# RMSNorm of each token group placed between projection and attention work, in a hybrid decoder layer on eight cores

## The chip, the cores and the metric

One Trainium2 chip, eight cores, one batch element per core. All cores run the same program on their own data and never exchange any. The metric is the device time in microseconds (us) of the slowest core for one execution.

## The reference

One decoder layer over x of 8 x 2048 x 1024, with 256 memory tokens per batch element. Three of its RMSNorms over the model width matter here: the one ahead of the combined input projection, the one ahead of cross-attention, the one ahead of the feed-forward block.

```python
h = rms_norm(x, norm_mix)
q_a, k_a, v_a, q_r, f_r, i_r, g_r = split(h @ w_in)
att = rms_norm(sliding_window_sink_attention(rotary(q_a), rotary(k_a), v_a, sinks))
rec = rms_norm_per_head(hgrn2_chunkwise(q_r, f_r, i_r)) * silu(g_r)
x = x + concat(att, rec) @ w_out
hq = rms_norm(x, norm_xattn)
x = x + cross_attention(hq @ w_xq, rms_norm(mem) @ w_xkv) @ w_xo
hf = rms_norm(x, norm_ffn)
gate, up = split(hf @ w_gate_up)
x = x + (silu(gate) * up) @ w_down
y = rms_norm(x, norm_final)
```

Here rms_norm(x, g) = x * rsqrt(mean(x*x) + 1e-6) * g.

## The kernel before

Everything is kept transposed: the 1024 features lie in 8 chunks of 128 partitions, the 2048 tokens run along the free dimension in NGRP = 4 groups of G = 512. X (float32) is the residual stream, HT (bfloat16) its normalised copy, BIG (bfloat16) holds in turn the memory input, the mixer output (MIX), the cross-attention output (XO) and the hidden layer (HID). PS0 to PS6 are seven banks of PSUM of 128 x 512 float32. SF and SB are 128 x 512 work tiles, float32 and bfloat16.

Weights come as units of 128 x 1024 through RING, a ring of eight slots. `w_release(upto)` lets GpSimd's queue start the load of as many further units as slots were given up; each load still waits by semaphore until TensorE's last reading matmul of its slot is done.

The program is written as straight code. Each engine runs its instructions in the order in which the Python emits them; `Ctx.op` adds a semaphore wait for every operand that another engine writes or still reads. There is no scheduler: the order in the source is the order on each engine.

`norm_T` (line 328) normalises one group. Per feature chunk ScalarE squares X into SB6 or SB7 in turn, and TensorE multiplies the square by a matrix of ones and adds it up in PS6 (below: the sum matmuls). ScalarE then makes the reciprocal root from PS6 with Ln and Exp into SF7 (`rsqrt_from`, line 288). VectorE then makes the eight HT chunks by `vstt` (line 279): X times gain times SF7. The stages in order:

- The normalised memory is projected to cross-attention keys and values.
- Four `norm_T` in a row (line 368) normalise all groups into HT.
- Sliding-window attention in 16 blocks of 128 tokens (line 497). Each token group needs "pieces": `swa_tables` (sine and cosine on VectorE and ScalarE), five `swa_proj` and one `swa_v`. Those of group 0 run first; those of group g + 1 are taken in the first three blocks of group g, behind `swa_tail_b`: three at block 0 of the group, two at blocks 1 and 2 each.
- The gated recurrence (lines 516 to 656), which reads HT of all groups.
- The output projection: `proj_add` (line 661) for eight units m, for each all four groups: eight matmuls, then VectorE adds the bank to X (line 269).
- Four `norm_T` (line 677), then cross-attention per head (line 684), which starts with the projection XQ of all groups.
- The cross-attention output projection (line 711), again eight `proj_add`, and four `norm_T` (line 732).
- The feed-forward block in three parts. In its last part (line 756) the down projection runs group by group instead of unit by unit, and `final_norm` of group g - 1 (line 717; as `norm_T`, but written into X and sent out) follows the matmuls of group g.

Of the kernel before, what the change touches and what calls it, by code (L numbers as in the profile page):

```python
# [9 lines left out]
ALU = mybir.AluOpType  # L10
# [3 lines left out]
G = 512  # L14
NGRP = 4
# [12 lines left out]
U_WO = 38  # L28
U_XQ = 46
U_XO = 54  # L30
# [146 lines left out]
def build(dbg=None, stop=None):  # L177
# [14 lines left out]
    X = nc.alloc_sbuf_tensor("X", [128, 8, S], F32)  # L192
    HT = nc.alloc_sbuf_tensor("HT", [128, 8, S], BF16)
# [21 lines left out]
    PS = [nc.alloc_psum_tensor("PS%d" % i, [128, G], F32) for i in range(7)]  # L215
# [9 lines left out]
    def psk(i):  # L225
        return ("ps", i)

    def sfk(i):
        return ("sf", i)

    def sbk(i):
        return ("sb", i)
# [5 lines left out]
    def w_pump():  # L238
        while WS.issued < min(NU, WS.rel + NS):
            u = WS.issued  # L240
            sl = u % NS
            ncol = _unit_cols(u)
            C.dma("pool", "ring%d" % sl, RING[:, sl, 0:ncol], wu[u, :, 0:ncol], writes=[("ring", sl)])
            WS.issued += 1

    def w_slot(u):
        assert u < WS.issued and u >= WS.rel, (u, WS.issued, WS.rel)
        return RING[:, u % NS, :], ("ring", u % NS)

    def w_release(upto):  # L250
        if upto > WS.rel:
            WS.rel = upto
        w_pump()

    def mm(out, lhsT, rhs, start, stop, reads, writes, inc=None):
        if inc is None:
            inc = stop
        return C.op("pe", lambda e: e.matmul(out, lhsT=lhsT, rhs=rhs, start=start, stop=stop),  # L258
                    reads=reads, writes=writes, inc=inc)

    def act(out, in_, func, reads, writes, scale=1.0, bias=0.0):
        return C.op("act", lambda e: e.activation(out=out, in_=in_, func=func, scale=scale, bias=bias),  # L262
                    reads=reads, writes=writes)
# [4 lines left out]
    def vtt(out, in0, in1, op, reads, writes, eng="dve"):  # L268
        return C.op(eng, lambda e: e.tensor_tensor(out=out, in0=in0, in1=in1, op=op), reads=reads, writes=writes)  # L269
# [18 lines left out]
    def rsqrt_from(ps_ap, pskey, sf_i, ncol, inv_n):  # L288
        r = SF[sf_i][:, 0:ncol]
        act(r, ps_ap, AF.Ln, [pskey], [sfk(sf_i)], scale=inv_n, bias=EPS)  # L290
        act(r, r, AF.Exp, [sfk(sf_i)], [sfk(sf_i)], scale=-0.5)
        return r
# [12 lines left out]
    try:  # L305
# [22 lines left out]
        def norm_T(src, srckey, gcol, dst, dstkey, t0, ncol, gi):  # L328
            ss = PS[6][:, 0:ncol]
            for c in range(8):  # L330
                sq = SB[6 + (c % 2)][:, 0:ncol]
                act(sq, src[:, c, t0:t0 + ncol], AF.Square, [srckey(c, gi)], [sbk(6 + (c % 2))])
                mm(ss, ONES, sq, c == 0, c == 7, [sbk(6 + (c % 2)), "CB"], [psk(6)])
            r = rsqrt_from(ss, psk(6), 7, ncol, 1.0 / DM)
            for c in range(8):
                vstt(dst[:, c, t0:t0 + ncol], src[:, c, t0:t0 + ncol], PRM[:, gcol + c:gcol + c + 1], r,
                     ALU.mult, ALU.mult, [srckey(c, gi), sfk(7), "PRM"], [dstkey(c, gi)])

        xkey = lambda c, g: ("X", c, g)
        hkey = lambda c, g: ("HT", c, g)  # L340
# [5 lines left out]
        for m in range(8):  # L346
            sl, sk = w_slot(U_XK + m)
            pb = m % 2
# [5 lines left out]
        for hf in range(2):  # L354
            for tt in range(2):
                pb = 2 + tt
                for c in range(8):
                    sl, sk = w_slot(U_XV + hf * 4 + c // 2)
# [6 lines left out]
        tap("xv", XV[:, :, :], [128, 2, DM], xvkeys, BF16)  # L365
        stage("xv")

        for g in range(NGRP):
            norm_T(X, xkey, 0, HT, hkey, g * G, G, g)
        tap("ht", HT[:, :, :], [128, 8, S], [hkey(c, g) for c in range(8) for g in range(NGRP)], BF16)  # L370
        stage("ht")

        MIX = BIG
        mixkey = lambda c, g: ("MIX", c, g)
# [17 lines left out]
        def swa_tables(g, bi):  # L392
            t0 = g * G
            ci, si = COSb[bi], SINb[bi]
            posi = SF[2][:, :].bitcast(I32)
            C.dma("sp", "pos", posi, pos[:, t0:t0 + G], writes=[sfk(2)])
            vcopy(SF[3][:, :], posi, [sfk(2)], [sfk(3)])
            vts(SF[3][:, :], SF[3][:, :], PRM[:, 56:57], None, ALU.mult, None, [sfk(3), "PRM"], [sfk(3)])
            ni = SF[2][:, :].bitcast(I32)
            vcopy(ni, SF[3][:, :], [sfk(3)], [sfk(2)])  # L400
            vcopy(SF[4][:, :], ni, [sfk(2)], [sfk(4)])
            vtt(SF[4][:, :], SF[3][:, :], SF[4][:, :], ALU.subtract, [sfk(3), sfk(4)], [sfk(4)])
            act(SF[si][:, :], SF[4][:, :], AF.Sin, [sfk(4), "PRM"], [sfk(si)], scale=PRM[:, 57:58])
            vts(SF[3][:, :], SF[3][:, :], 0.25, None, ALU.add, None, [sfk(3)], [sfk(3)])
            vcopy(ni, SF[3][:, :], [sfk(3)], [sfk(2)])
            vcopy(SF[4][:, :], ni, [sfk(2)], [sfk(4)])
            vtt(SF[4][:, :], SF[3][:, :], SF[4][:, :], ALU.subtract, [sfk(3), sfk(4)], [sfk(4)])
            act(SF[ci][:, :], SF[4][:, :], AF.Sin, [sfk(4)], [sfk(ci)], scale=TWO_PI)

        def swa_proj(g, bi, i):  # L410
            t0 = g * G
            ci, si = COSb[bi], SINb[bi]
            proj_T(U_QA + i, 2, g)
            acopy(SB[7][:, :], PS[2][:, :], [psk(2)], [sbk(7)])
            mm(PS[3][:, :], PSW, SB[7][:, :], True, True, [sbk(7), "CB"], [psk(3)])
            vtt(SF[2][:, :], PS[2][:, :], SF[ci][:, :], ALU.mult, [psk(2), sfk(ci)], [sfk(2)])
            vtt(SF[3][:, :], PS[3][:, :], SF[si][:, :], ALU.mult, [psk(3), sfk(si)], [sfk(3)])
            if i < 4:
                vtt(QAb[bi][:, i, :], SF[2][:, :], SF[3][:, :], ALU.add, [sfk(2), sfk(3)], [qakey(bi, i)])
            else:  # L420
                vtt(KA[:, t0:t0 + G], SF[2][:, :], SF[3][:, :], ALU.add, [sfk(2), sfk(3)], [("KA", g)])

        def swa_v(g):
            t0 = g * G
            sl, sk = w_slot(U_VA)
            for tt in range(4):
                for c in range(8):
                    mm(PS[2][:, tt * 128:(tt + 1) * 128], HT[:, c, t0 + tt * 128:t0 + (tt + 1) * 128],
                       sl[:, c * 128:(c + 1) * 128], c == 0, c == 7, [sk, hkey(c, g)], [psk(2)])
            acopy(VA[:, 4 * g:4 * g + 4, :].rearrange("p a b -> p (a b)"), PS[2][:, :], [psk(2)], [("VA", g)])  # L430
# [55 lines left out]

        def swa_pieces(g):
            bi = g % 2
            return [lambda: swa_tables(g, bi)] + [(lambda i=i: swa_proj(g, bi, i)) for i in range(5)] + [lambda: swa_v(g)]

        for f in swa_pieces(0):
            f()
# [4 lines left out]
        for n in range(16):  # L497
            g, j = divmod(n, 4)
# [162 lines left out]
        def proj_add(u, m, src, srckeyf, nk, pbase):  # L661
            sl, sk = w_slot(u)
            for g in range(NGRP):
                pb = pbase + (g % 2)
                for c in range(nk):
                    mm(PS[pb][:, :], sl[:, c * 128:(c + 1) * 128], src[:, c, g * G:(g + 1) * G], c == 0, c == nk - 1,
                       [sk, srckeyf(c, g)], [psk(pb)])
                vtt(X[:, m, g * G:(g + 1) * G], PS[pb][:, :], X[:, m, g * G:(g + 1) * G], ALU.add,
                    [psk(pb), xkey(m, g)], [xkey(m, g)])

        for m in range(8):
            proj_add(U_WO + m, m, MIX, mixkey, 8, 2 * (m % 2))
            w_release(U_WO + m + 1)
        tap("x1", X[:, :, :], [128, 8, S], [xkey(c, g) for c in range(8) for g in range(NGRP)])
        stage("x1")

        for g in range(NGRP):
            norm_T(X, xkey, 8, HT, hkey, g * G, G, g)
        XO = BIG
        xokey = lambda c, g: ("XO", c, g)  # L680
        C.alias([("XQ", dc, g) for dc in range(2) for g in range(NGRP)],
# [2 lines left out]
        for h in range(4):  # L684
            for dc in range(2):
                u = U_XQ + 2 * h + dc
                sl, sk = w_slot(u)
                for g in range(NGRP):
                    pb = g % 2
# [3 lines left out]
            for g in range(NGRP):  # L693
                t0 = g * G
                for kt in range(2):
                    pb = 2 + kt
# [8 lines left out]
                for dc in range(2):  # L705
                    pb = 5 + dc
# [1 line left out]
                        mm(PS[pb][:, :], XV[:, kt, h * 256 + dc * 128:h * 256 + (dc + 1) * 128], SB[kt][:, :], kt == 0, kt == 1,  # L708
                           xvkeys + [sbk(kt)], [psk(pb)])
                    vtt(XO[:, 2 * h + dc, t0:t0 + G], PS[pb][:, :], SF[0][:, :], ALU.mult, [psk(pb), sfk(0)], [xokey(2 * h + dc, g)])  # L710
        for m in range(8):
            proj_add(U_XO + m, m, XO, xokey, 8, 2 * (m % 2))
            w_release(U_XO + m + 1)
        tap("x2", X[:, :, :], [128, 8, S], [xkey(c, g) for c in range(8) for g in range(NGRP)])
        stage("x2")

# [12 lines left out]
                    C.dma("sp", "out", yv[:, c - 3:c + 1, t0:t0 + G], X[:, c - 3:c + 1, t0:t0 + G],  # L729
                          reads=[xkey(cc, g) for cc in range(c - 3, c + 1)])  # L730

        for g in range(NGRP):
            norm_T(X, xkey, 24, HT, hkey, g * G, G, g)
        HID = BIG
        hidkey = lambda c, g: ("HID", c, g)
        C.alias([hidkey(c, g) for c in range(8) for g in range(NGRP)], [xokey(c, g) for c in range(8) for g in range(NGRP)])
# [1 line left out]
        for t, J in enumerate(THIRDS):  # L738
# [16 lines left out]
            else:  # L755
                for g in range(NGRP):
                    for m in range(8):
                        sl, sk = w_slot(u + m)
                        pb = 4 + (m % 2)
# [157 lines left out]
```

How the kernel before makes its waits and increments, by code:

```python
    def _wait(self, es, need):  # L99
        for sid, (sem, val) in need.items():
            if sid.startswith("d_"):
                val = self.dsem[sid[2:]][1]
            if es.seen.get(sid, 0) >= val:
                continue
            if sid == es.name and es.name == "pe":
                continue
            if sid == es.name and es.pending and val > es.count:
                raise RuntimeError("wait on own pending instruction")
            es.eng.wait_ge(sem, val)
            es.seen[sid] = val
# [10 lines left out]
    def op(self, engname, fn, reads=(), writes=(), inc=True):  # L121
        inc = True
        psr = [k for k in reads if isinstance(k, tuple) and k[0] == "ps"]
        if psr:
            reads = [k for k in reads if k not in psr]
            writes = list(writes) + psr
        es = self.E[engname]
        self._wait(es, self._deps(reads, writes))
        ins = fn(es.eng)
        if inc:
            es.count += 1
            ins.then_inc(es.sem, 1)
            tok = (es.name, es.sem, es.count)
            es.pending = False
        else:
# [41 lines left out]
def build(dbg=None, stop=None):  # L177
# [589 lines left out]
                final_norm(NGRP - 1)  # L767
                u += 8
                w_release(u)
        assert u == NU
    except _Stop:
        pass
    for nm in ("out", "dbg"):
        if nm in C.dsem:
            d = C.dsem[nm]
            nc.sync.wait_ge(d[0], d[1])
    return nc, dbg_out
```

## Time and profile before

| what | us |
|---|---|
| runs before: median of 2 | 1485.14 |
| lowest and highest of these | 1452.93 and 1517.36 |
| the profiled execution, its own time | 1464.04 |
| span of its slowest core (core 7), first to last instruction | 1463.0 |
| span of its fastest core (core 3) | 1448.0 |

Times in the rows are microseconds from the start of core 7's span. A row of the timeline gives start, length, engine, source line, operation, destination and sources, shapes, how many were merged, and in brackets the idle time of that engine just before and what ended it. PE is TensorE's matmuls, PEld its weight loads, DVE VectorE, ACT ScalarE, POOL GpSimd, SP SyncE. The granted clock is the share of TensorE's full 2.4 GHz; 0.50 is 1.2 GHz.

### The profile page before, as it was taken

The page shows a single profiled execution, that of the slowest core. Times are in us where ns is not written, and L with a number is a line of the kernel's source. Part 1 is how long each engine was busy: PE and PEld are TensorE (multiplying, and loading weights), DVE is VectorE, ACT ScalarE, POOL GpSimd, SP SyncE. Part 2 cuts the span into 40 slices and gives each one's busy share as a digit, 9 for nine tenths or more (in the row PEclk, how much of TensorE's full clock was granted, in tenths as well). Part 3 has the DMA queues.
Part 4 walks back from the last instruction along what each step waited for, and adds up shares of the span by engine and source line. Part 5 has one row for each costly group of instructions (what it writes and reads, how often), then busy time and mean ns, then how long its engine had stood idle before and what let it go on. Part 6 is the DMA issues. An engine that isn't in the chain of part 4 may idle for free.

```text
span 1463.0 us, 16323 instructions; the slowest of 8 cores (1448.0 to 1463.0 us)
## 1 busy us (share of the span) xinstructions
PE 1117.3 (76%) x5186; PEld 491.6 (34%) x5186; DVE 546.6 (37%) x904; ACT 498.9 (34%) x920; POOL 146.7 (10%) x199
## 2 busy tenths in 40 slices
PE   2545545454677776777979989799999999999975
PEld 1212122121333333333423334234444444444421
DVE  1074444433455555553353124442233123321344
ACT  2253444445455555553054550431100110011032
POOL 1100000000232322221000000000000001000000
PEclk9757676665766667666869999789999999999986
DMA  9900000110001010202201112112222222221114
GB/s 224 211 10 8 1 7 1 22 29 0 1 7 24 0 30 1 30 1 37 36 15 15 28 17 37 22 15 44 41 39 37 38 32 43 41 43 27 26 64 167
DMA packets 29266, 53.71 MB, mean 37 GB/s; under 512 B 2688, under 2 KB 5888, under 8 KB 29184
## 3 DMA queue, kind: packets, MB, share of 16 engines
q0 software_dynamic: 18864, 33.76, 15.5%
q1 hardware_dynamic: 10320, 18.91, 4.0%
q8 instruction: 45, 0.74, 0.2%
q14 instruction: 37, 0.30, 0.1%
HBM read 78.02 MB, written 8.39 MB: 59 GB/s over the span
## 4 chain that ended last, share of the span: by engine, by line
PE 60%; ACT 16%; DVE 10%; issue 9%; DMA 2%; DVEq 1%; ACTq 0%; SPq 0%; POOL 0%; POOLq 0%
PE PS L258 60%; ACT SF L262 7%; ACT SB L262 5%; DVE S L279 3%; ACT L262 2%; DVE SF L269 2%; DVE SF L541 1%; ACT SB L266 1%; DMA RING<-wu 1%; DVE SB L269 1%; DMA BIG<-memT 1%; DVE X L279 1%; DVE SF L283 1%; DVE BIG L279 1%; DVEq L109 1%
## 5 line engine op out<-in xcount | busy, mean ns | idle before, releaser
L258 PE MATMUL PS<-HT,RING 128*128 128x512 bf16 x2208 | 539.5, 408 | 3.2 <-DVE SF L269 3.2
L258 PEld LDWEIGHTS PS<-HT,RING 128*128 128x128 bf16 x2208 | 227.4, 104 | 289.9 <-issue 83.0
L258 PE MATMUL PS<-BIG,RING 128*128 128x512 bf16 (+1 forms) x1280 | 292.6, 393 | 12.6 <-DVE X L269 9.4
L262 ACT ACTIVATE SF<-PS 128x512 f32<-128x512 f32 (+2 forms) x201 | 114.2, 569 | 410.0 <-PE PS L258 409.7
L258 PE MATMUL PS<-SB,CB 128*128 128x512 bf16 (+3 forms) x330 | 124.6, 482 | 157.0 <-ACT SB L262 104.9
L269 DVE TENSOR_TENSOR BIG<-PS,SF 128x512 bf16<-128x512 f32 x120 | 81.5, 690 | 318.5 <-PE PS L258 318.5
L258 PEld LDWEIGHTS PS<-BIG,RING 128*128 128x128 bf16 x1280 | 130.5, 102 | 173.4 <-issue 60.3
L269 DVE TENSOR_TENSOR X<-PS,X 128x512 f32<-128x512 f32 x160 | 110.5, 691 | 162.4 <-PE PS L258 162.4
L149 POOL DMA_DIRECT2D RING<-wu x130 | 69.0, 535 | 968.4 <-PE PS L258 968.1
L262 ACT ACTIVATE SB<-X 128x512 bf16<-128x512 f32 x128 | 74.1, 621 | 187.4 <-PE PS L258 162.4
L258 PEld LDWEIGHTS PS<-SB,CB 128*128 128x128 bf16 (+1 forms) x330 | 36.5, 121 | 248.2 <-issue 244.2
L269 DVE TENSOR_TENSOR SF<-PS,SF 128x512 f32<-128x512 f32 x72 | 48.5, 690 | 152.6 <-ACT SF L262 116.8
L279 DVE SCALAR_TENSOR_TENSOR HT<-X,PRM,SF 128x512 bf16<-128x512 f32 x96 | 64.7, 746 | 71.2 <-ACT SF L262 71.2
L269 POOL TENSOR_TENSOR SB<-SF 128x512 bf16<-128x512 f32 x48 | 60.7, 1265 | 252.1 <-PE PS L258 134.1
L262 ACT ACT_TABLE_LOAD x42 | 53.9, 1283 | 55.0 <-PE PS L258 31.1
L266 ACT CAST SGB<-S 128x128 bf16<-128x128 f32 x128 | 38.0, 298 | 97.2 <-DVE S L279 97.2
L258 PE MATMUL PS<-SB,SWAX 128*64 128x512 bf16 x62 | 19.1, 626 | 67.8 <-DVE SF L269 64.8
L262 ACT ACTIVATE SB<-PS 128x512 bf16<-128x512 f32 x110 | 60.7, 597 | 13.0 <-PE PS L258 9.7
L258 PE MATMUL PS<-SB 64*128 64x128 bf16 (+1 forms) x256 | 32.2, 263 | 28.9 <-DVE SB L269 25.9
L286 DVE RECIPROCAL SF<-SF 128x512 f32<-128x512 f32 x16 | 53.6, 3353 | 1.6
L262 ACT ACTIVATE SF<-SF 128x512 f32<-128x512 f32 (+2 forms) x85 | 48.2, 567 | 13.1 <-DVE SF L269 5.7
L279 DVE SCALAR_TENSOR_TENSOR BIG<-SF,PRM 128x128 bf16<-128x128 f32 (+1 forms) x80 | 30.2, 427 | 58.7 <-ACT SF L262 56.7
(54 smaller groups left out, 556.9 us busy)
## 6 DMA issues: line engine op xcount, KB each, us to landing
RING<-wu POOLq DMA_DIRECT2D x114, 256.0 KB, 4.4
X<-xT SPq DMA_DIRECT2D x8, 1024.0 KB, 24.0
yT<-X SPq DMA_DIRECT2D x8, 1024.0 KB, 4.5
RING<-wu POOLq DMA_DIRECT2D x16, 224.0 KB, 4.1
BIG<-memT SPq DMA_DIRECT2D x8, 128.0 KB, 9.8
SF<-pos SPq DMA_DIRECT2D x4, 256.0 KB, 2.9
CB<-cst POOLq DMA_DIRECT2D x1, 192.0 KB, 5.4
PRM<-prm SPq DMA_DIRECT2D x1, 32.0 KB, 1.8
```

The lines of the kernel that those rows point to most:

```text
L109: es.eng.wait_ge(sem, val)
L149: es.eng.dma_start(out=out, in_=in_).then_inc(d[0], 16)
L258: return C.op("pe", lambda e: e.matmul(out, lhsT=lhsT, rhs=rhs, start=start, stop=stop), reads=reads, writes=writes, inc=inc)
L262: return C.op("act", lambda e: e.activation(out=out, in_=in_, func=func, scale=scale, bias=bias), reads=reads, writes=writes)
L266: return C.op("act", lambda e: e.copy(out=out, in_=in_), reads=reads, writes=writes)
L269: return C.op(eng, lambda e: e.tensor_tensor(out=out, in0=in0, in1=in1, op=op), reads=reads, writes=writes)
L279: return C.op("dve", lambda e: e.scalar_tensor_tensor(out=out, in0=in0, scalar=scalar, in1=in1, op0=op0, op1=op1), reads=reads, writes=writes)
L283: return C.op(eng, lambda e: e.tensor_copy(out=out, in_=in_), reads=reads, writes=writes)
L286: return C.op("dve", lambda e: e.reciprocal(out=out, in_=in_), reads=reads, writes=writes)
L541: C.op("dve", lambda e: e.tensor_tensor_scan(out=SF[1][:, :], data0=SF[3][:, :], data1=SF[8][:, :], initial=1.0, op0=ALU.mult, op1=ALU.max ...
```

## The change

Three places are reordered; no arithmetic is added or taken away.

1. Ahead of attention only group 0 is normalised. `norm_T` of group g (1 to 3) becomes the start of that group's first piece, ahead of its `swa_tables`.
2. The output projection runs group by group: all eight units for group 0, then for group 1, and so on. After the matmuls of group g (g at least 1) stands `norm_T` of group g - 1, after the last also that of group 3. All eight ring slots are given up together at the end.
3. The cross-attention output projection likewise, with the norm for the feed-forward block.

```diff
-        for g in range(NGRP):
-            norm_T(X, xkey, 0, HT, hkey, g * G, G, g)
+        norm_T(X, xkey, 0, HT, hkey, 0, G, 0)
...
         def swa_pieces(g):
             bi = g % 2
-            return [lambda: swa_tables(g, bi)] + [(lambda i=i: swa_proj(g, bi, i)) for i in range(5)] + [lambda: swa_v(g)]
+            pcs = [lambda: swa_tables(g, bi)] + [(lambda i=i: swa_proj(g, bi, i)) for i in range(5)] + [lambda: swa_v(g)]
+            if g > 0:
+                first = pcs[0]
+                pcs[0] = lambda: (norm_T(X, xkey, 0, HT, hkey, g * G, G, g), first())
+            return pcs
...
-        for m in range(8):
-            proj_add(U_WO + m, m, MIX, mixkey, 8, 2 * (m % 2))
-            w_release(U_WO + m + 1)
+        def proj_add_gouter(u0, src, srckeyf, nk, after_group):
+            for g in range(NGRP):
+                for m in range(8):
+                    sl, sk = w_slot(u0 + m)
+                    pb = 2 * (m % 2) + (g % 2)
+                    for c in range(nk):
+                        mm(PS[pb][:, :], sl[:, c * 128:(c + 1) * 128], src[:, c, g * G:(g + 1) * G], c == 0, c == nk - 1,
+                           [sk, srckeyf(c, g)], [psk(pb)])
+                    vtt(X[:, m, g * G:(g + 1) * G], PS[pb][:, :], X[:, m, g * G:(g + 1) * G], ALU.add,
+                        [psk(pb), xkey(m, g)], [xkey(m, g)])
+                if g >= 1:
+                    after_group(g - 1)
+            after_group(NGRP - 1)
+            w_release(u0 + 8)
+
+        proj_add_gouter(U_WO, MIX, mixkey, 8, lambda g: norm_T(X, xkey, 8, HT, hkey, g * G, G, g))
...
-        for g in range(NGRP):
-            norm_T(X, xkey, 8, HT, hkey, g * G, G, g)
...
-        for m in range(8):
-            proj_add(U_XO + m, m, XO, xokey, 8, 2 * (m % 2))
-            w_release(U_XO + m + 1)
+        proj_add_gouter(U_XO, XO, xokey, 8, lambda g: norm_T(X, xkey, 24, HT, hkey, g * G, G, g))
...
-        for g in range(NGRP):
-            norm_T(X, xkey, 24, HT, hkey, g * G, G, g)
```

ScalarE, end of attention block 0 (the difference, lines with + are new). The first two rows are Ln and Exp of `swa_tail_b`, `SB<-X` are the squares of `norm_T`, and `SF<-SF,PRM` is the first sine of the next group's tables:

```order
 L262 ACTIVATE SF<-PS 128x128
 L262 ACTIVATE SF<-SF 128x128
+L262 ACTIVATE SB<-X 128x512 x8
+L262 ACTIVATE SF<-PS 128x512
+L262 ACTIVATE SF<-SF 128x512
 L262 ACTIVATE SF<-SF,PRM 128x512
 L262 ACTIVATE SF<-SF 128x512
```

The eight squares, Ln and Exp of the next group's norm now stand between the tail of the block and the sines.

VectorE at the same place, before: the division and gains of the block's tail, then the tables (the casts and what follows).

```order
L269 TENSOR_TENSOR SF<-PS,SF 128x512
L279 SCALAR_TENSOR_TENSOR BIG<-SF,PRM 128x128 x4
L283 CAST SF<-SF 128x512
L273 TENSOR_SCALAR SF<-SF,PRM 128x512
L283 CAST SF<-SF 128x512 x2
```

VectorE there, after the change:

```order
L269 TENSOR_TENSOR SF<-PS,SF 128x512
L279 SCALAR_TENSOR_TENSOR BIG<-SF,PRM 128x128 x4
L279 SCALAR_TENSOR_TENSOR HT<-X,PRM,SF 128x512 x8
L283 CAST SF<-SF 128x512
L273 TENSOR_SCALAR SF<-SF,PRM 128x512
L283 CAST SF<-SF 128x512 x2
```

The eight HT instructions of the norm now stand ahead of the tables of the same group.

VectorE from cross-attention's output (`BIG<-PS,SF`) to the first hidden rows of the feed-forward block (the second `BIG<-PS,SF`); `X<-PS,X` are the additions that empty PSUM:

```order
 L269 TENSOR_TENSOR BIG<-PS,SF 128x512 x32
-L269 TENSOR_TENSOR X<-PS,X 128x512 x32
-L279 SCALAR_TENSOR_TENSOR HT<-X,PRM,SF 128x512 x32
+L269 TENSOR_TENSOR X<-PS,X 128x512 x16
+L279 SCALAR_TENSOR_TENSOR HT<-X,PRM,SF 128x512 x8
+L269 TENSOR_TENSOR X<-PS,X 128x512 x8
+L279 SCALAR_TENSOR_TENSOR HT<-X,PRM,SF 128x512 x8
+L269 TENSOR_TENSOR X<-PS,X 128x512 x8
+L279 SCALAR_TENSOR_TENSOR HT<-X,PRM,SF 128x512 x16
 L269 TENSOR_TENSOR BIG<-PS,SF 128x512 x32
```

The HT instructions of groups 0 and 1 now stand ahead of the additions of groups 2 and 3. The output projection has the same pattern.

## Rows read from the trace of the kernel before

**Rows 1.** page, first line and busy time by engine

```profile
span 1463.0 us, 16323 instructions; the slowest of 8 cores (1448.0 to 1463.0 us)
...
PE 1117.3 (76%) x5186; PEld 491.6 (34%) x5186; DVE 546.6 (37%) x904; ACT 498.9 (34%) x920; POOL 146.7 (10%) x199
```

**Rows 2.** page, chain that ended last, shares of the span by engine

```profile
PE 60%; ACT 16%; DVE 10%; issue 9%; DMA 2%; DVEq 1%; ACTq 0%; SPq 0%; POOL 0%; POOLq 0%
```

**Rows 3.** timeline, core 7, norms ahead of attention (start, length, instruction, idle before)

```profile
71.88 0.63 ACT L262 ACTIVATE SF<-SF 128x512 f32<-128x512 f32 x1
...
72.61 5.39 DVE L279 SCALAR_TENSOR_TENSOR HT<-X,PRM,SF 128x512 bf16<-128x512 f32 x8 [40.65 <-ACT SF L262]
...
80.16 5.39 DVE L279 SCALAR_TENSOR_TENSOR HT<-X,PRM,SF 128x512 bf16<-128x512 f32 x8 [2.16 <-ACT SF L262]
...
95.26 5.39 DVE L279 SCALAR_TENSOR_TENSOR HT<-X,PRM,SF 128x512 bf16<-128x512 f32 x8 [2.16 <-ACT SF L262]
100.57 0.42 DVE L283 CAST SF<-SF 128x512 f32<-128x512 int32 x1
```

**Rows 4.** timeline, core 7, attention block 0 and the tables of group 1

```profile
140.82 0.31 ACT L262 ACTIVATE SF<-SF 128x128 f32<-128x128 f32 x1
...
141.24 1.14 DVE L279 SCALAR_TENSOR_TENSOR BIG<-SF,PRM 128x128 bf16<-128x128 f32 x4 [3.61 <-ACT SF L262]
...
142.29 0.42 DVE L283 CAST SF<-SF 128x512 f32<-128x512 int32 x1
...
149.93 0.58 PE L258 MATMUL PS<-SB,CB 128*128 128x512 bf16 x1 [6.76 <-ACT SB L266]
```

**Rows 5.** timeline, core 7, output projection and the norms behind it

```profile
674.77 15.45 PE L258 MATMUL PS<-BIG,RING 128*128 128x512 bf16 x53
...
742.57 0.59 PE L258 MATMUL PS<-SB,CB 128*128 128x512 bf16 x2
...
747.51 0.60 ACT L262 ACTIVATE SF<-PS 128x512 f32<-128x512 f32 x1 [0.82 <-PE PS L258]
...
769.86 2.77 PE L258 MATMUL PS<-HT,RING 128*128 128x512 bf16 x6
770.16 0.60 ACT L262 ACTIVATE SF<-PS 128x512 f32<-128x512 f32 x1 [0.82 <-PE PS L258]
```

**Rows 6.** timeline, core 7, last stage, groups 2 and 3

```profile
1416.02 0.59 PE L258 MATMUL PS<-SB,CB 128*128 128x512 bf16 x2
...
1420.76 0.60 ACT L262 ACTIVATE SF<-PS 128x512 f32<-128x512 f32 x1 [0.62 <-PE PS L258]
...
1422.18 5.39 DVE L279 SCALAR_TENSOR_TENSOR X<-X,PRM,SF 128x512 f32<-128x512 f32 x8 [5.19 <-ACT SF L262]
...
1427.49 1.28 DVE L269 TENSOR_TENSOR X<-PS,X 128x512 f32<-128x512 f32 x2
...
1428.32 11.35 PE L258 MATMUL PS<-BIG,RING 128*128 128x512 bf16 x42 [4.63 <-DVE X L269]
...
1439.50 0.59 PE L258 MATMUL PS<-SB,CB 128*128 128x512 bf16 x2
```

**Rows 7.** chain of waits, core 7, cross-attention output projection (start, length, what)

```profile
874.19 56.72 PE PS L258 x262
```

**Rows 8.** windows, cores 5 and 7; third number from the end is the granted clock

```profile
core 5: us, PE busy (x) PEld busy (x) DVE busy (x) ACT busy (x) POOL busy (x), PEclk, DMA share, GB/s
694.00:704.00 10.00, 10.00 (x49) 4.52 (x47) 3.79 (x7) 0.00 (x0) 0.53 (x1) 1.00 0.18 28
...
core 7: us, PE busy (x) PEld busy (x) DVE busy (x) ACT busy (x) POOL busy (x), PEclk, DMA share, GB/s
694.00:704.00 10.00, 10.00 (x40) 4.16 (x39) 3.04 (x5) 0.00 (x0) 0.71 (x2) 0.81 0.25 31
1428.00:1432.00 4.00, 3.68 (x9) 1.34 (x10) 1.20 (x3) 0.00 (x0) 0.00 (x0) 0.50 0.87 323
```

**Rows 9.** page, DMA issues: weight units, KB each, us from issue to landing

```profile
RING<-wu POOLq DMA_DIRECT2D x114, 256.0 KB, 4.4
```

More of the change, by code:

```diff
@@ L669, in proj_add @@
                     [psk(pb), xkey(m, g)], [xkey(m, g)])
-        for m in range(8):
-            proj_add(U_WO + m, m, MIX, mixkey, 8, 2 * (m % 2))
-            w_release(U_WO + m + 1)
+        def proj_add_gouter(u0, src, srckeyf, nk, after_group):
[12 more added lines that the diff above has]
+            w_release(u0 + 8)
+        HT2 = HT
+        proj_add_gouter(U_WO, MIX, mixkey, 8, lambda g: norm_T(X, xkey, 8, HT, hkey, g * G, G, g))
         tap("x1", X[:, :, :], [128, 8, S], [xkey(c, g) for c in range(8) for g in range(NGRP)])
         stage("x1")
-        for g in range(NGRP):
-            norm_T(X, xkey, 8, HT, hkey, g * G, G, g)
         XO = BIG
```

## The prediction

> **What bounds the kernel now.** I read the page first: TensorE is busy 76% of the span, ScalarE and VectorE about a third each [rows 1]. So no engine is full, and what counts is who waits for whom. The chain that ended last is 60% TensorE, 16% ScalarE, 10% VectorE and 9% issue [rows 2]: in some stages the matmuls are the bound, in others a serial chain over three engines is. The edits touch both kinds, so the timeline of each place decides, not the busy shares.
>
> Ahead of attention the four norms follow each other at a steady distance: the HT instructions of group 0 start at 72.61, of group 1 at 80.16, of group 3 at 95.26 [rows 3], that is 7.55 us a norm. VectorE's own work in one is 5.39 us; the rest is the round trip of squares, sums, Ln and Exp. Then the tables of group 0 start at 100.57.
>
> Inside attention the bound is such a chain too. At the end of block 0 the tail's Exp starts at 140.82, its four products at 141.24, the tables at 142.29 [rows 4]; TensorE then sits idle 6.76 us until ScalarE, behind the sines, has copied a projection out [rows 4].
>
> Behind the output projection stand four more norms: sum matmuls from 742.57, first Ln at 747.51, fourth Ln at 770.16, first projection of cross-attention at 769.86 [rows 5]. So 27.29 us pass in which TensorE does nothing but sums. The same stands behind cross-attention's output projection.
>
> The last stage is the best witness, as it is already written as the two projections will be. The sums of a norm start at 1416.02, its Ln at 1420.76, the eight VectorE products at 1422.18; the additions that free PSUM come only at 1427.49, and TensorE, idle 4.63 us behind VectorE, goes on at 1428.32 [rows 6].
>
> **The change, part by part.** Three norms leave the start, and the tables of group 0 start right behind the HT instructions of group 0: 95.26 - 72.61 = 22.65 us gained [rows 3].
>
> They come back inside attention, at three block ends. There the norm stands in line on every engine that the chain uses. ScalarE's Exp ends at 140.82 + 0.31 = 141.13 [rows 4]. In the norms of before, 80.16 - (71.88 + 0.63) = 7.65 us lie between the end of an Exp and the next norm's first HT instruction [rows 3]. So HT starts at 148.78 and ends 5.39 later, at 154.17. The tables started 0.09 us before the tail's products ended (142.38) and now start at 154.08 instead of 142.29: 11.79 us later. The projection hides beside this: its inputs are ready at 154.17, when the tables only begin, and its result waits for ScalarE behind the sines as before. I find no slack that takes up the delay, since VectorE's casts, the sines and the copies follow one another. Three times 11.79 is 35.37. The bounds: nothing, if the norm fell wholly into idle time, and 7.55 + 5.39 = 12.94 a group if not even the small overlap at the seam were left. I take 11.79, since it is laid out from rows at this very place. Attention: 35.37 - 22.65 = +12.72.
>
> Cross-attention's output projection next. Before, 256 matmuls stand there at full clock, 56.72 / 262 = 0.2165 us each [rows 7], and then the 27.29. Groups 0 and 1 go on as before, so compare from their end: 128 x 0.2165 = 27.71 for groups 2 and 3, plus 27.29, is 55.00. After, group 2 and group 3 each cost a cycle as in the last stage. From the first sum to the third unit's first matmul it is 1428.32 - 1416.02 = 12.30. The two units ahead of it fill their banks meanwhile and hide. The third cannot start: its bank is emptied by an addition that stands on VectorE behind eight HT instructions. From there to the next sums 1439.50 - 1428.32 = 11.18 [rows 6]. That stage has 42 matmuls there, seven a unit; here there are 48, so 6 x 0.2165 = 1.30 more. One cycle is 24.78, two are 49.56. Behind group 3 stand two norms: 4.74 to the first Ln [rows 6], (770.16 - 747.51) / 3 = 7.55 to the second, and the first projection 0.30 before it [rows 5]: 11.99. Sum 61.55 against 55.00: +6.55. Two long norms were exposed and two still are; the two interleaved ones cost 10.9 us above their 64 matmuls, more than the 7.55 they cost in a row. The bounds of a cycle: 13.86 + 4.44 = 18.30 if only the sums were exposed, which makes the stage -6.4; and 12.30 + 48 x 0.433 = 33.1 if each burst ran at half clock to its end, which makes it +23.2. I take the row.
>
> The output projection is the same, but on core 7, the slowest, its matmuls run from 674.77 to 742.57, 0.265 us each [rows 5], at a granted clock of 0.81, while core 5 of the same die has 1.00 [rows 8]. Groups 2 and 3 there took 33.90 instead of 27.71, so before counts 61.19, and the change +0.36 if the bursts between waits run at full clock. The last stage's later matmuls did. If 0.81 holds in the bursts, 48 x 0.049 = 2.3 more each: +5.0. I take +0.36, because the 11.18 is from core 7 itself. A core without the 0.81 pays 6.55 here too, but starts up to 15 us lower (span 1448.0) [rows 1], so core 7 stays the slowest in this sum.
>
> The limiter, weighed: core 7 at 0.81 beside core 5 at 1.00 [rows 8]. The Trainium skill, TensorE: Matmul & The Clock Gate, Part 1, names a limiter to 13/16 that takes a whole die. The rows show 13/16 on part of the die only. By the page all cores would stay at 0.81 there, and the stage would be +5.0 instead of +0.36.
>
> Edits at no cost. The eight weight loads of the next stage were let go unit by unit and are now let go together in the source. But GpSimd's queue holds nothing else there and each load waits only for its slot's last matmul, which falls in group 3. A load lands 4.4 us after its issue [rows 9], and the first is needed some 30 us later. All eight units of a projection must now be there in its first group; they are released a stage earlier. If that cover were gone, it would cost one landing, 4.4 us a stage. SyncE's position loads do not pass anything. The sum matmuls, squares and products are the same in number.
>
> Sum: 12.72 + 6.55 + 0.36 = +19.6 us on the profiled execution's 1464.04: 1483.7. That execution lies between the two runs shown, 21 below their median of 1485.14. On a core at full clock throughout it would be 12.72 + 2 x 6.55 = +25.8 on a span of some 1448. The two are +1.3% and +1.8%.
>
> **The rivals.** First, slower: the bursts never get their clock back. In the last stage core 7 has a granted clock of 0.50 in the 4 us behind the gap [rows 8], and 42 matmuls take 11.35 instead of 9.09 [rows 6]. With four new gaps, and a clock that stays at 0.50 through each burst of 48, every cycle gains 8.3: 33 more, 1517. It decides from 2.4 us more a burst on, since 29.3 us is 2%. Against it: the burst of rows 6 lost only 2.3 and recovered on the way.
>
> Second: attention absorbs the norms, as ScalarE and VectorE are idle two thirds of the span [rows 1]. Then 22.65 are gained and nothing paid: 1464.04 - 22.65 + 6.91 = 1448. For it: the idle shares, and TensorE idle for 6.76. Against it: the idle time is waiting in one chain, and the norm is put in its middle.
>
> Third: the norms hide everywhere, beside matmuls too; then the cycle is 18.30, the stages give -6.4 and -12.6, and the time is 1464.04 - 22.65 - 19.0 = 1422. Against it: the last stage's 4.63 idle behind VectorE. On this rival the Trainium skill, TensorE: Matmul & The Clock Gate, Loop structure matters more than you think, has a rule: a VectorE copy out of PSUM beside matmuls does no harm, since the next matmuls follow at once. By that rule VectorE's part of the cycle costs nothing; rows 6 say otherwise, as the copy stands behind eight other instructions.
>
> That the reordering does not take place is excluded by the order of the instructions.
>
> **How the numbers follow.** A measurement of this kernel can tell about 2% from no change. The forecast has 0.66: its own range is 1468 to 1500 (the stage terms 2 us either way, the clock of the output projection, 11 us between two executions), of which 0.14 lies above 2% and 0.52 within. The slower rival has 0.14, attention absorbing has 0.14 (within 2%), all hidden has 0.06 (faster). So slower 0.28, within 0.66, faster 0.06. The range reaches down to the second rival, 1448, and up to 1512, short of the first rival's 1517: outside are the third rival and part of the first.
>
> **What would show it.** Right: the tables of group 0 start near 78, and those of group 1 about 11.8 us later behind the tail's Exp than before, with eight HT instructions between. In both projections TensorE idles some 4 us after the second unit of groups 2 and 3, ended by VectorE's additions; from the first sums to the next stage's first projection it takes about 61.5. Wrong: tables less than 8 us late, no gap at the third unit, or bursts of 48 that take over 15 us.

## The result and the profile after

The changed kernel takes 1474.45 us (median of 11 runs, 1473.63 to 1610.27), the kernel before 1459.02 (median of 10 runs, 1451.27 to 1594.05). The ratio is 1.0148, 95% interval 1.0091 to 1.0205: a slowdown of 1.5%, clear of no change. It leaves out the executions over 1.5% above the fastest of their kernel (one of the eleven, three of the ten); the others have medians of 1474.42 and 1452.93.

The changed kernel's page: first line, busy times, chain by engine.

```profile
span 1473.0 us, 16406 instructions; the slowest of 8 cores (1468.8 to 1473.0 us)
...
PE 1099.5 (75%) x5186; PEld 483.1 (33%) x5186; DVE 545.8 (37%) x904; ACT 499.1 (34%) x920; POOL 146.6 (10%) x199
...
PE 59%; ACT 15%; DVE 13%; issue 9%; DMA 2%; DVEq 1%; ACTq 0%; SPq 0%; POOL 0%; POOLq 0%
```

ScalarE's and VectorE's busy times are what they were [rows 1], as no work was added. TensorE's fell from 1117.3 to 1099.5, but the first figure is that of core 7 with its granted clock of 0.81 [rows 8]; on core 3 it was 1089.9 before. The end moved from 1463.0 to 1473.0, and the chain has VectorE at 13% instead of 10% [rows 2]. So it is order that costs, and the rows below show where.

The timeline of the slowest core, core 3, at the start of attention and at the end of block 0:

```profile
72.17 5.39 DVE L279 SCALAR_TENSOR_TENSOR HT<-X,PRM,SF 128x512 bf16<-128x512 f32 x8 [40.19 <-ACT SF L262]
...
77.48 0.42 DVE L283 CAST SF<-SF 128x512 f32<-128x512 int32 x1
...
119.69 0.31 ACT L262 ACTIVATE SF<-SF 128x128 f32<-128x128 f32 x1
...
127.64 5.39 DVE L279 SCALAR_TENSOR_TENSOR HT<-X,PRM,SF 128x512 bf16<-128x512 f32 x8 [6.41 <-ACT SF L262]
...
132.95 0.42 DVE L283 CAST SF<-SF 128x512 f32<-128x512 int32 x1
...
139.87 0.57 ACT L266 CAST SB<-PS 128x512 bf16<-128x512 f32 x1
...
140.58 0.58 PE L258 MATMUL PS<-SB,CB 128*128 128x512 bf16 x1 [6.81 <-ACT SB L266]
...
381.36 1.14 DVE L279 SCALAR_TENSOR_TENSOR BIG<-SF,PRM 128x128 bf16<-128x128 f32 x4 [2.33 <-ACT SF L262]
```

Before, on core 7, the copy at the end of block 0 and the last products of attention:

```profile
149.22 0.57 ACT L266 CAST SB<-PS 128x512 bf16<-128x512 f32 x1
...
368.12 1.14 DVE L279 SCALAR_TENSOR_TENSOR BIG<-SF,PRM 128x128 bf16<-128x128 f32 x4 [2.33 <-ACT SF L262]
```

These rows answer to [rows 3, 4]. The tables of group 0 start at 77.48 instead of 100.57. Behind the tail's Exp (119.69) the tables of group 1 start after 13.26 us; before it was 142.29 - 140.82 = 1.47. Between them stands the norm: squares, sums, Ln and Exp until the HT instructions at 127.64, then 5.39 of these. TensorE's idle time ahead of 140.58 is as long as before: the projection (128.54 to 133.76) was finished long since and waited for the copy behind the sines. The last products of attention start 381.36 - 368.12 = 13.24 us later than before.

The output projection on the same core:

```profile
717.44 0.59 PE L258 MATMUL PS<-SB,CB 128*128 128x512 bf16 x2
...
722.18 0.60 ACT L262 ACTIVATE SF<-PS 128x512 f32<-128x512 f32 x1 [0.62 <-PE PS L258]
...
723.60 5.39 DVE L279 SCALAR_TENSOR_TENSOR HT<-X,PRM,SF 128x512 bf16<-128x512 f32 x8 [5.20 <-ACT SF L262]
728.90 1.28 DVE L269 TENSOR_TENSOR X<-PS,X 128x512 f32<-128x512 f32 x2
...
729.73 1.87 PE L258 MATMUL PS<-BIG,RING 128*128 128x512 bf16 x4 [4.20 <-DVE X L269]
...
741.54 0.59 PE L258 MATMUL PS<-SB,CB 128*128 128x512 bf16 x2
...
753.83 2.72 PE L258 MATMUL PS<-BIG,RING 128*128 128x512 bf16 x6 [4.20 <-DVE X L269]
...
765.53 0.59 PE L258 MATMUL PS<-SB,CB 128*128 128x512 bf16 x2
...
777.30 3.19 PE L258 MATMUL PS<-HT,RING 128*128 128x512 bf16 x7
```

They answer to [rows 5, 6]. The first sums start at 717.44, the HT instructions at 723.60 and the additions that free the banks only at 728.90; TensorE, idle 4.20 behind VectorE, goes on at 729.73. It happens again at 753.83. From the first sums to the first projection of cross-attention it is 777.30 - 717.44 = 59.86 us.

Cross-attention's output projection:

```profile
909.92 0.59 PE L258 MATMUL PS<-SB,CB 128*128 128x512 bf16 x2
...
914.56 4.84 PE L258 MATMUL PS<-BIG,RING 128*128 128x512 bf16 x16
...
922.42 10.52 PE L258 MATMUL PS<-BIG,RING 128*128 128x512 bf16 x48 [3.03 <-DVE X L269]
...
932.78 0.59 PE L258 MATMUL PS<-SB,CB 128*128 128x512 bf16 x2
...
945.07 11.82 PE L258 MATMUL PS<-BIG,RING 128*128 128x512 bf16 x48 [4.20 <-DVE X L269]
...
956.73 0.59 PE L258 MATMUL PS<-SB,CB 128*128 128x512 bf16 x2
...
968.50 1.91 PE L258 MATMUL PS<-HT,RING 128*128 128x512 bf16 x4
```

Here it is 968.50 - 909.92 = 58.58 us, against 55.00 for the same work at full clock before: 27.71 of matmuls [rows 7] and 27.29 of norms, the latter read behind the output projection [rows 5].

The output projection once more, in a window on core 7:

```profile
core 7: us, PE busy (x) PEld busy (x) DVE busy (x) ACT busy (x) POOL busy (x), PEclk, DMA share, GB/s
700.00:710.00 10.00, 10.00 (x48) 4.55 (x47) 4.15 (x6) 0.00 (x0) 0.00 (x0) 1.00 0.00 0
```

The granted clock is 1.00 where [rows 8] has 0.81 for this core.

### The profile page after: what moved, and what is told of

It reads as the page before. It is cut to its first block, busy times and chain, and to the rows that moved or that the text cites. A ratio compares the mean times of both kernels' runs of the same rounds, so it can differ in the third digit from the quotient of the medians.

```text
span 1473.0 us, 16406 instructions; the slowest of 8 cores (1468.8 to 1473.0 us)
## 1 busy us (share of the span) xinstructions
PE 1099.5 (75%) x5186; PEld 483.1 (33%) x5186; DVE 545.8 (37%) x904; ACT 499.1 (34%) x920; POOL 146.6 (10%) x199
## 4 chain that ended last, share of the span: by engine, by line
PE 59%; ACT 15%; DVE 13%; issue 9%; DMA 2%; DVEq 1%; ACTq 0%; SPq 0%; POOL 0%; POOLq 0%
PE PS L258 58%; ACT SF L262 7%; ACT SB L262 5%; DVE S L279 3%; DVE HT L279 2%; ACT L262 2%; DVE SF L269 2%; DVE SF L544 1%; ACT SB L266 1%; DMA RING<-wu 1%; DVE SB L269 1%; DVE X L279 1%; DMA BIG<-memT 1%; DVE SF L283 1%; DVE X L269 1%
## 5 line engine op out<-in xcount | busy, mean ns | idle before, releaser
L258 PE MATMUL PS<-BIG,RING 128*128 128x512 bf16 (+1 forms) x1280 | 287.3, 387 | 29.4 <-DVE X L269 26.2
L258 PE MATMUL PS<-SB,CB 128*128 128x512 bf16 (+3 forms) x330 | 116.8, 456 | 143.7 <-ACT SB L262 95.3
```

## The experiments

All are compared with the kernel before, run on the same chip between them (two chips, medians 1452.58 and 1452.17); 1% is 14.5 us. The code shown is a part of each edit, cut at `...`.

**Attention alone.** `norm_T` of groups 1 to 3 goes into the pieces as in the change; projections and their norms stay.

```diff
-        for g in range(NGRP):
-            norm_T(X, xkey, 0, HT, hkey, g * G, G, g)
+        norm_T(X, xkey, 0, HT, hkey, 0, G, 0)
...
+                pcs[0] = lambda: (norm_T(X, xkey, 0, HT, hkey, g * G, G, g), first())
```

> Only the norms of the attention stage are moved; both projections and their norms are as before. Theory (three norms stand in line in the attention chain, 11.8 us each, and 22.65 us are saved at the start): 12.7 us over the kernel before, about 1464.7 where before has 1452. Rival (attention absorbs the norms): 22.7 us under it, about 1429. If the whole slowdown of about 22 us comes from attention, 1474.

Measured: ratio 1.0076 (1.0054 to 1.0098), 11.0 us more. The theory's 12.7 lies inside the interval; the rival's gain is excluded.

**Projections alone.** The other half of the change.

```diff
-            if g > 0:
-                first = pcs[0]
-                pcs[0] = lambda: (norm_T(X, xkey, 0, HT, hkey, g * G, G, g), first())
...
-        norm_T(X, xkey, 0, HT, hkey, 0, G, 0)
+        for g in range(NGRP):
+            norm_T(X, xkey, 0, HT, hkey, g * G, G, g)
```

(against the changed kernel)

> Only the two output projections run by groups with the norms between; attention is as before. Theory (read from the changed kernel's trace: 59.9 and 58.6 us from the first sums to the next stage, against 55.0): about 8.5 us over the kernel before, 1460.5 where before has 1452, and this and the attention part alone add up to the whole change. Rival (the projections gain and all the loss is in attention): 1452 or less.

Measured: ratio 1.0080 (1.0058 to 1.0102), 11.6 us more, with 8.5 at the lower edge; the rival is excluded. The two halves give 1.56% together, the whole change 1.48%: within their intervals they add up.

**The order of the loops alone.** Group by group, but all four norms behind the projection (against the changed kernel; attention as before).

```diff
-                if g >= 1:
-                    after_group(g - 1)
-            after_group(NGRP - 1)
             w_release(u0 + 8)
+            for g in range(NGRP):
+                after_group(g)
```

> The two projections run group by group, but all four norms stand behind them as before; attention is as before. Theory (the order of the loops by itself costs nothing, nor do the eight weight units let go together): 1452, within 2 us of the kernel before. Rival (two PSUM banks a group, or the weights released late, cost something): 4.4 us or more a stage, 1461.

Measured: ratio 0.9999 (0.9989 to 1.0009). Neither the order of the units, nor two banks a group, nor the weights let go together cost anything beyond 0.1%. All the loss in the projections comes from where the norms stand.

**Products between the additions.** The HT instruction of chunk m of group g - 2 stands behind the addition of unit m of group g; squares and sums stay in one place (against the changed kernel; attention as before).

```diff
                     vtt(X[:, m, g * G:(g + 1) * G], PS[pb][:, :], X[:, m, g * G:(g + 1) * G], ALU.add,
                         [psk(pb), xkey(m, g)], [xkey(m, g)])
+                    if g >= 2:
+                        prod1(m, g - 2, gcol)
                 if g >= 1:
-                    after_group(g - 1)
+                    for c in range(8):
+                        stat1(c, g - 1)
+                    root()
```

> As the projections alone, but the eight HT products of a group's norm are given to VectorE one behind each addition of the next group, not all ahead of them. Theory (TensorE's gap behind the second unit comes from VectorE's order): the gap of some 4 us is gone, a cycle takes 18.3 us, the two stages 48.4 us each from the first sums to the next stage against 55.0 before; 13 us under the kernel before, about 1439. Rival (the sums and the clock behind them are what costs): no more than 2 us under the projections alone, about 1459.

Measured: ratio 0.9947 (0.9930 to 0.9965), 7.7 us less than before and some 19 less than the projections alone. The timeline of its slowest core, core 7, group 2 of the output projection:

```profile
703.73 0.59 PE L258 MATMUL PS<-SB,CB 128*128 128x512 bf16 x2
...
708.21 13.97 PE L258 MATMUL PS<-BIG,RING 128*128 128x512 bf16 x64
708.47 0.60 ACT L262 ACTIVATE SF<-PS 128x512 f32<-128x512 f32 x1 [0.62 <-PE PS L258]
...
710.21 0.69 DVE L269 TENSOR_TENSOR X<-PS,X 128x512 f32<-128x512 f32 x1 [5.51 <-PE PS L258]
710.81 0.74 DVE L279 SCALAR_TENSOR_TENSOR HT<-X,PRM,SF 128x512 bf16<-128x512 f32 x1
...
722.02 0.59 PE L258 MATMUL PS<-SB,CB 128*128 128x512 bf16 x2
...
726.66 15.25 PE L258 MATMUL PS<-BIG,RING 128*128 128x512 bf16 x64
...
741.75 0.59 PE L258 MATMUL PS<-SB,CB 128*128 128x512 bf16 x2
```

The 64 matmuls now run in one stretch of 13.97 us; additions and products alternate on VectorE, and the next sums come 18.3 us after the last ones (703.73 to 722.02) instead of 24.1 (717.44 to 741.54 in the changed kernel). So VectorE's order made the gap. The expected 13 us were not reached: the second cycle ran into a fallen clock behind its sums (0.50 in 726 to 728) and took 19.7 instead of 18.3, its 64 matmuls 15.25 us. In cross-attention's output projection both cycles did (19.6 and 20.0).

**Sums between the units too.** One square and one sum matmul of the group before behind each unit's matmuls (against the last version).

```diff
+                    if g >= 1:
+                        stat1(m, g - 1)
                 if g >= 1:
-                    for c in range(8):
-                        stat1(c, g - 1)
                     root()
```

> As the products between additions, and the squares and sum matmuls of the group before also stand one behind each unit's matmuls; only the last group's norm stays behind the projection. Attention as before. Theory (the exposed sums cost 4.5 us each time and their pause costs clock): a cycle is 64 + 8 matmuls at 0.2165, 15.6 us; from the end of group 1's units about 1.7 + 2 x 15.6 + 4.6 = 37.5 us a stage against 55.0 before; two stages 35 us less, about 1418. Rival (squares, sums and products beside dense matmuls slow them, or the bound moves to VectorE): above 1435.

Measured: ratio 0.9864 (0.9846 to 0.9882), 19.8 us less; the rival's 1435 is the upper edge of the interval, and all four runs lie below 1433. But only 57% of the expected 35 came. Its timeline on core 3:

```profile
708.64 0.38 PE L258 MATMUL PS<-SB,CB 128*128 128x512 bf16 x1 [0.35 <-ACT SB L262]
...
726.00 0.38 PE L258 MATMUL PS<-SB,CB 128*128 128x512 bf16 x1 [1.65 <-ACT SB L262]
...
739.59 0.38 PE L258 MATMUL PS<-SB,CB 128*128 128x512 bf16 x1
...
741.36 0.60 ACT L262 ACTIVATE SF<-PS 128x512 f32<-128x512 f32 x1 [4.55 <-DVE HT L279]
...
743.35 5.48 PE L258 MATMUL PS<-SB,CB 128*128 128x512 bf16 x8 [3.38 <-ACT SB L262]
...
748.62 2.67 PE L258 MATMUL PS<-HT,RING 128*128 128x512 bf16 x7
```

A cycle takes 726.00 - 708.64 = 17.36 and not 15.6, as the first square of a group stands on ScalarE behind Ln and Exp of the last, and TensorE waits 1.65 for it. And from the last of the interleaved sums to the first projection of cross-attention it is 748.62 - 739.59 = 9.03 us, not 4.6: Ln comes at 741.36, and the last group's squares and sums stand behind it. There Ln itself waits for VectorE (`<-DVE HT`): it writes SF7, which the last product of the group before still reads. The Ln ahead of 726.00 also starts right behind such a product (ended 723.86, Ln at 724.01). A second tile for the root was not tried.

**Tables ahead of the products.** As attention alone, but `swa_tables` is emitted inside `norm_T`, between Exp and the HT instructions.

```diff
             r = rsqrt_from(ss, psk(6), 7, ncol, 1.0 / DM)
+            if between is not None:
+                between()
             for c in range(8):
...
+                pcs[0] = lambda: norm_T(X, xkey, 0, HT, hkey, g * G, G, g, first)
```

> As the attention part alone, but the tables of a group are given to the engines ahead of the eight HT products of its norm (behind its sums, Ln and Exp). Theory (the order on VectorE sets the delay): VectorE makes the tables while ScalarE squares and sums; then only the sines wait for ScalarE and the projection for the products, so a group costs some 6 to 9 us instead of 11.8, and the kernel lies 5 to 16 us under the attention part alone, 1448 to 1459. Rival (the norm's length is paid whatever the order inside the lump): 1462 to 1465, as the attention part alone.

Measured: ratio 1.0010 (1.0000 to 1.0019), some 9.6 us under attention alone by the two ratios, inside the expected 5 to 16; the rival is excluded. The timeline of core 1, end of block 0:

```profile
119.51 0.31 ACT L262 ACTIVATE SF<-SF 128x128 f32<-128x128 f32 x1
...
120.98 0.42 DVE L283 CAST SF<-SF 128x512 f32<-128x512 int32 x1
...
128.70 0.72 ACT L262 ACTIVATE SF<-SF,PRM 128x512 f32<-128x512 f32 x1
...
130.66 5.38 DVE L279 SCALAR_TENSOR_TENSOR HT<-X,PRM,SF 128x512 bf16<-128x512 f32 x8
...
136.87 0.59 ACT L266 CAST SB<-PS 128x512 bf16<-128x512 f32 x1 [5.40 <-PE PS L258]
```

VectorE starts the tables at 120.98 while ScalarE squares, but the first sine still waits for the norm's Exp, and the projection's copy for the HT instructions: from the tail's Exp to that copy 17.36 us, against 20.18 in the changed kernel (119.69 to 139.87) and 8.40 before (140.82 to 149.22). Some 9 us are left at this block end, inside the expected 6 to 9.

**Attention cut up.** Norm of group 1: squares and sums directly behind group 0's, products two by two behind the projections of group 0. Groups 2 and 3: four squares behind the tail's square in two blocks, four sums ahead of the block's products with the values, four HT products ahead of the tail's products. The sums use the eighth bank of PSUM, the squares a part of BIG that is free there.

```diff
+            n_dve(n)
             act(SB[6][:, :], SF[8][:, :], AF.Square, [sfk(8)], [sbk(6)])
+            n_act(n)
...
             swa_tail_a(n)
+            n_pe(n)
             if n + 1 < 16:
```

> Attention alone: the same three norms, but cut up: squares into ScalarE's gap behind the tail's square, sums into TensorE's gap ahead of the block's products with the values, HT products into VectorE's gap ahead of the tail's products; group 1's squares beside group 0's products. Projections as before. Theory (the price of 11.8 us a group comes from the whole norm standing in one place of the chain, and the gaps are real): most of the 22.65 us is gained, 15 to 23 us under the kernel before, 1430 to 1437. Rival (the engines' queues have no usable gap there, the work has to be paid wherever it stands): at or above 1452.

Measured: ratio 0.9846 (0.9829 to 0.9864), 22.4 us less (19.8 to 24.8), so about all of the 22.65 that leaving the start can give. Block 0 on core 7:

```profile
116.88 0.63 ACT L265 ACTIVATE SB<-SF 128x512 bf16<-128x512 f32 x1 [0.89 <-DVE SF L272]
...
117.42 2.17 ACT L265 ACTIVATE BIG<-X 128x512 bf16<-128x512 f32 x4
...
119.62 0.28 ACT L265 ACTIVATE SF<-PS 128x128 f32<-128x128 f32 x1
...
119.99 0.31 ACT L265 ACTIVATE SF<-SF 128x128 f32<-128x128 f32 x1
...
121.46 0.42 DVE L286 CAST SF<-SF 128x512 f32<-128x512 int32 x1
...
129.09 0.59 PE L261 MATMUL PS<-SB,CB 128*128 128x512 bf16 x1 [6.55 <-ACT SB L269]
```

The four squares (117.42) end before the Ln that the tail waits for (119.62). From the tail's Exp to the tables it is 121.46 - 119.99 = 1.47, as before: at this place the four squares cost nothing. The cut-up norms also have work tiles of their own; whether these alone would have helped the norm as one lump was not tried.

**Both cut up.** The edits of the last version and of the sums between the units, in one kernel.

```diff
+            n_pe(n)
...
+                    if g >= 1:
+                        stat1(m, g - 1)
```

> The attention part cut up and the two projections with products and sums between. If the gains of the two add up: about 35 + 19 us under the kernel before, some 1398; if they share a cover, less than the sum of the two measured beside it.

Measured: ratio 0.9699 (0.9678 to 0.9720), 43.7 us less than before; the two parts give 1.36% and 1.54%, together 2.90%, and the whole 3.01%. They add up, so they share no cover. The expected 1398 was not reached because it counted 35 us for the projections. This version beats both kernels.

## Why the prediction was right or wrong

**The time and its sign.** 1474.45 lies in the range, and the slowdown, 1.5%, is within the +1.3% to +1.8% of the sum. But the forecast was 1483.7, beside a median of 1485.14 for the kernel before, and most of the chance stood on "within 2%": so it said that nothing would be seen. What was measured is within 2% and yet clear of no change, and slower; the interval, 0.57% either way, was finer than the 2% of the forecast. The step that failed is the base: the sum was put on the 1464.04 of an execution whose core 7 had a clock of 0.81 in the output projection, with "so core 7 stays the slowest in this sum". The kernel before has a median of 1452.93, some 11 us less, so the 0.81 belonged to that execution and not to the kernel. In the profiled execution of the changed kernel no core keeps that clock there: from 700 to 710 all eight have 1.00.

The prediction's other line, +25.8 on some 1448, gives 1474, which is what came, and that is in part luck. The measured change is 1474.42 - 1452.93 = 21.5, so 25.8 is too large, and 1448 is the span of the fastest core and too low as a base; the two errors cancel.

The Trainium skill, TensorE: Matmul & The Clock Gate, Part 1, has a limiter that takes a whole die to 13/16. This trace does not agree: in the output projection before, 0.81 stood on cores 6 and 7, and cores 4 and 5 of the same die had 1.00.

**Attention, +12.72.** Right. The seam was forecast at +11.79 us and measured at 13.26 - 1.47 = 11.79. The whole stage ended 13.24 us later, and the part alone costs 11.0 with an interval that holds 12.7. That no slack takes it up was right for one lump; the cut-up version shows that the slack is there for pieces of two to four instructions.

**Cross-attention's output projection, +6.55.** The mechanism is the one named, the size is too large: 58.58 - 55.00 = +3.58. The term that was mis-sized is the burst, 11.18 + 1.30 = 12.48 to the next sums, taken from the last stage on core 7, where the clock was 0.50 in all of the four us behind the gap [rows 8]. Here the two bursts took 932.78 - 922.42 = 10.36 and 956.73 - 945.07 = 11.66, in the output projection 11.81 and 11.70. The two here make up 2.94 of the 61.55 - 58.58 = 2.97 that the sum was off.

**The output projection, +0.36.** 59.86 - 55.00 = +4.86 at full clock. The +0.36 came from setting 0.81 before against full clock after, the same error as the base; the 6.55 for a core without it was the better row, less the excess for the bursts.

**Edits at no cost.** Right: the order of the loops, with the weights let go together, gives 0.9999.

**The rivals.** The clock lost for whole bursts did not come: at most 1.6 us were lost in one (11.97 against 48 x 0.2165 = 10.39). Attention absorbing the norms, and norms hidden beside matmuls, were excluded as the change has it. Both are true of other orders, in whole or in part: cut up, attention pays next to nothing, and over a third of the time of the projections' norms (19.8 of 54.6 us) is gone. The Trainium skill, TensorE: Matmul & The Clock Gate, Loop structure matters more than you think, has a VectorE copy out of PSUM leave the matmuls dense, the next ones following at once. The run with alternating products agrees, where 64 matmuls took 13.97 us in one stretch; the changed kernel, where eight other instructions stand ahead of the additions, does not, with 4.20 us of idle TensorE.

## What to carry to other kernels

That an engine is idle two thirds of the time does not say that it has room for a long piece of work. In a chain over engines that each work in order, a norm put in as one lump cost 11.79 us at a block end; cut into pieces that fit the single waits it cost next to nothing. When work is moved between matmul groups, look at what the new instructions stand ahead of on the engine that empties PSUM. And before a sum is put on a profiled time, compare the clocks of its cores: here two of the eight had a lower one in one stage, and the base was some 11 us too high by it.

## What the runs showed of the hardware that was not expected

The same sequence on one core (eight sum matmuls with pauses, 16 matmuls, a wait for VectorE, 48 matmuls) lost clock at different moments and paid differently for it. These are windows on core 3 of the changed kernel; the third number from the end is the granted clock.

```profile
730.00:732.00 2.00, 2.00 (x6) 0.76 (x5) 0.18 (x1) 0.00 (x0) 0.00 (x0) 0.50 0.00 0
914.00:916.00 2.00, 2.00 (x6) 0.74 (x6) 0.00 (x0) 1.08 (x3) 0.00 (x0) 0.50 0.00 0
918.00:922.00 4.00, 1.39 (x7) 0.42 (x5) 4.00 (x7) 0.00 (x0) 0.00 (x0) 1.00 0.00 0
```

In the output projection the clock is 0.50 behind the wait of 4.20 us that ends at 729.73, and the 48 matmuls took 11.97 us. In cross-attention's output projection it is 0.50 already ahead of the wait: the 16 matmuls took 4.84 us instead of 3.62. It is back at 1.00 during the wait, which is 3.03 us long, and the 48 matmuls behind it took 10.52, which is full speed from the start. There the clock fell in the cover of VectorE's work, and TensorE had to wait for that anyway. What decides when it falls was not tried.
